# Early slots and gathers for the first two expert pairs, in a block that joins routing and experts

**Profile.** The page is one execution under the profiler, slowest core; times in us unless marked ns, Lnnn a source line. Parts: engine busy times, 40 slices in busy tenths (PEclk is TensorE's granted clock), DMA queues, the critical chain, the costliest instruction groups (busy, mean ns, idle before and its releaser), DMA issues. The chain is left out here.

```text
span 1042.7 us, 14354 instructions
## 1 busy us (share of the span) xinstructions
PE 879.5 (84%) x5710; PEld 623.7 (60%) x5710; DVE 525.3 (50%) x867; ACT 349.9 (34%) x636; POOL 134.7 (13%) x153
## 2 busy tenths in 40 slices
PE   8999999998888877999997777799349997878790
PEld 6888888876666546887785665688323442323230
DVE  5576358926756644637365465542643342222235
ACT  5434224425555554547352243433100110000010
POOL 2000017810000000015032000001011111111000
PEclk9999999999999998999998798899559999889895
DMA  8222042557888668024330354744747999999947
GB/s 283 81 82 81 1 122 74 200 157 267 336 289 292 229 227 328 1 81 162 115 128 14 145 206 178 237 186 178 286 184 319 420 420 420 422 420 422 420 204 280
DMA packets 73238, 231.86 MB, mean 222 GB/s; under 512 B 22352, under 2 KB 22992, under 8 KB 58704
## 3 DMA queue, kind: packets, MB, share of 16 engines
q1 hardware_dynamic: 64048, 220.33, 55.4%
q0 software_dynamic: 4608, 9.45, 2.4%
q10 hardware_dynamic: 4512, 1.12, 0.5%
HBM read 219.47 MB, written 18.74 MB: 228 GB/s over the span
## 5 line engine op out<-in xcount | busy, mean ns | idle before, releaser
L2445 PE MATMUL bank<-gate_up,slot_rows_t 128*64 128x512 f32 x512 | 129.3, 663 | 25.2 <-DMA gate_up<-w_exp_up 23.3
L2445 PEld LDWEIGHTS bank<-gate_up,slot_rows_t 128*64 128x64 f32 x512 | 42.5, 151 | 109.8 <-issue 78.6
L2650 DVE TENSOR_TENSOR slot_rows_t<-bank,g_moe 128x512 f32<-128x512 f32 x32 | 20.7, 686 | 150.4 <-PE bank L2439 150.4
L403 PE MATMUL bank<-in_wh,in_hth 128*128 128x512 f32 x224 | 89.0, 397 | 1.8 <-DVE in_htl L323 1.8
L405 PE MATMUL bank<-in_wh,in_htl 128*128 128x512 f32 x224 | 87.4, 390 | 0.0
L404 PE MATMUL bank<-in_wl,in_hth 128*128 128x512 f32 x224 | 87.3, 390 | 0.0
L1417 PE MATMUL bank<-mid_wh,mid_hth 128*128 128x512 f32 x160 | 64.1, 400 | 5.5 <-DVE mid_wl L1583 5.5
L2459 PE MATMUL bank<-down,hidden_t 128*64 128x512 f32 x256 | 58.5, 597 | 8.4 <-issue 7.3
L2603 ACT ACTIVATE swish<-bank 128x256 f32<-128x256 f32 x16 | 6.1, 384 | 176.1 <-PE bank L2445 176.1
L1418 PE MATMUL bank<-mid_wl,mid_hth 128*128 128x512 f32 x160 | 63.3, 396 | 0.0
L1420 PE MATMUL bank<-mid_wh,mid_htl 128*128 128x512 f32 x128 | 50.9, 397 | 0.0
(11 more groups left out here) (365 smaller groups left out, 1861.3 us busy)
## 6 DMA issues: line engine op xcount, KB each, us to landing
gate_up<-w_exp_gate SPq DMA_DIRECT2D x32, 1024.0 KB, 22.0
gate_up<-w_exp_up SPq DMA_DIRECT2D x32, 1024.0 KB, 24.6
down<-w_exp_down SPq DMA_DIRECT2D x32, 1024.0 KB, 23.0
in_w<-w_in SPq DMA_DIRECT2D x6, 2048.0 KB, 8.2
k_part<-cache_win_k SPq DMA_DIRECT2D x24, 512.0 KB, 5.1
v_part<-cache_win_v SPq DMA_DIRECT2D x24, 512.0 KB, 5.8
k_part<-cache_win_k SPq DMA_DIRECT2D x8, 1024.0 KB, 10.2
v_part<-cache_win_v SPq DMA_DIRECT2D x8, 1024.0 KB, 8.5
```

The costliest lines, as they stand in the source:

```text
L403: pe.matmul(o, hi, wh[b % 2][:, c, :], start=(c == 0), stop=False)
L2445: last = pe.matmul(bank[64 * h:64 * h + 64, :], B.xt[k % 2][:, c, 64 * h:64 * h + 64], B.gu[k % 3][h][:, :, c, :], start=(c == 0), stop=(c ...
```

**Old kernel.**

- median of 3 runs: 1045.92 us (1045.82 to 1049.62)
- the profiled execution: 1044.74 us, span 1042.7 us
- TensorE busy: 879.5 us, 84% of the span
- VectorE busy: 525.3 us, 50%
- ScalarE busy: 349.9 us, 34%
- DMA: 231.86 MB, mean 222 GB/s
- mean granted TensorE clock: 0.929

**Task.**

```python
def one_block(t):
    lg = (t @ w_rg).astype(F32) + b_rg.astype(F32)
    pg = jax.nn.softmax(lg, axis=-1)
    oh_g = jax.nn.one_hot(jnp.argmax(lg, axis=-1), N_GROUPS, dtype=F32)
    p_top = jnp.sum(pg * oh_g, axis=-1)
    le = jnp.einsum('td,gde->tge', t, w_re).astype(F32) + b_re.astype(F32)
    le_sel = jnp.einsum('tge,tg->te', le, oh_g)
    top_v, top_i = lax.top_k(le_sel, TOP_K_IN_GROUP)
    w2 = jax.nn.softmax(top_v, axis=-1) * p_top[:, None]
    ...
    hid = jax.nn.silu(jnp.einsum('td,edf->tef', t, w_eg)) * jnp.einsum('td,edf->tef', t, w_eu)
    return jnp.einsum('tef,efd->td', hid * gate[..., None].astype(hid.dtype), w_ed)
```

**Modification.** The routing becomes a class whose parts run inside the block of the experts, so the boundary between the two is gone, and the engines read the number of overflow pairs only after the 16 regular ones. Right after the ranks, VectorE makes one-hots of the slots of experts 0 to 3 alone, TensorE looks them up, and the first two gathers go out; the slots of all pairs follow later. The two softmax parts of the routing weights come after the masks, the sums over earlier experts are taken by five shifted additions in place of a 32 x 32 table, which drops out of the constants, and one joint look-up serves tokens and output rows. ScalarE instead of VectorE stores the turned rows of the first two pairs, four pieces for each half. TensorE runs twenty matmuls on zeros while the masks are made. The second half of the down weights of pair 2 is asked for when VectorE has read the last constants.

```diff
-               ("ovs", OV), ("ovpairs", NOVP), ("valid", NT), ("token", NT), ("out_row", 2 * NT), ("dump", 1), ("before", NE * NE)):
+               ("ovs", OV), ("ovpairs", NOVP), ("valid", NT), ("token", NT), ("out_row", 2 * NT), ("dump", 1)):
...
+class Route:
...
+        e = m.Z + 25600
+        self.first = [m.at(f"first_slots{k}", e + 2048 + 1024 * k, [NT, P], F32R) for k in range(2)]
+        self.token_r = m.at("token_r", turn + 152, [NT, 2], F32R)
+        self.still = m.at("route_still", e + 1024, [512], F32R)
...
+        self.counts = m.bank[7][:, 0:NE * (NT + 1)].rearrange("p (t e) -> p t e", t=NT + 1)
+        self.index = m.bank[7][:, 256:256 + 2 * NPW]
+        self.first_index = m.bank[0][:, 0:4].rearrange("p (k n) -> p k n", k=2)
...
+    def sync(self, sp):
+        ex = self.m.experts
+        pair_ids = lambda k: [slice(i, i + 1) for i in (2 * k, 2 * k + 1)]
+        sp.dma_start(self.tri[:], self.a["c_tri"]).then_inc(self.tri_in, 16)
+        ex.load_gate_up(sp, 1, pair_ids(1), ex.gate_up_in[1], (0,))
+        ex.load_down(sp, 1, pair_ids(1), ex.down_in[1])
+        ex.load_gate_up(sp, 2, pair_ids(2), ex.gate_up_in[2])
+        ex.load_down(sp, 2, pair_ids(2), ex.down_in[2], (0,))
+        sp.wait_ge(self.consts_read, 1)
+        ex.load_down(sp, 2, pair_ids(2), ex.down_in[2], (1,))
+
+    def gpsimd(self, pool):
+        m = self.m
+        pool.memset(self.still[:].bitcast(F32), 0.0).then_inc(self.still_set, 1)
+        pool.memset(self.ones[:].bitcast(F32), 1.0).then_inc(self.ones_done, 1)
+        pool.memset(self.both[:, NT, :].bitcast(F32), 0.0).then_inc(self.ones_done, 1)
+        pool.wait_ge(m.rows_stored[0], 48)
+        pool.wait_ge(m.rows_stored[1], 32)
+        pool.wait_ge(self.first_indexed, 1)
+        for k in range(2):
+            m.experts.gather(pool, m, k, m.experts.rows[k][:], m.rows_gathered[k])
+        pool.wait_ge(self.indexed, 1)
+
+    def scalar(self, act):
+        e4, v = self.e4, self.v
+        act.wait_ge(self.exp_in, 1)
+        act.activation(e4[0][:, :, 0:NG], e4[0][:, :, 0:NG], ACT.Exp).then_inc(self.exp_out, 1)
+        act.wait_ge(self.exp_in, 2)
+        act.activation(v(2), v(2), ACT.Exp).then_inc(self.exp_out, 1)
+
+    def rank(self, pe):
+        ones, both, counts = self.ones, self.both, self.counts
+        pe.wait_ge(self.still_set, 1)
+        for _ in range(20):
+            pe.matmul(self.m.bank[0][:], self.still[:, 0:P], self.still[:], start=True, stop=True)
+        pe.wait_ge(self.tri_done, 1)
+        pe.wait_ge(self.mask_done, 1)
+        pe.wait_ge(self.ones_done, 2)
+        pe.matmul(counts, ones[:], across(both[:, NT, :], 1, NT + 1), start=True, stop=False)
+        for u in range(NT):
+            pe.matmul(counts[:, u + 1:, :], ones[:], across(both[:, u, :], 1, NT - u), start=False, stop=False,
+                      skip_group_check=True)
+        pe.matmul(counts, self.tri_r[:], both[:], start=False, stop=True).then_inc(self.rank_done, 1)
+
+    def look_up(self, pe):
+        pe.wait_ge(self.oh_done, 1)
+        for k in range(2):
+            for t in range(NT):
+                last = pe.matmul(self.index, self.sa[:, k, t, :], self.pb[:, k, t, :],
+                                 start=(k == 0 and t == 0), stop=(k == 1 and t == NT - 1), skip_group_check=True)
+        last.then_inc(self.ix_done, 1)
+
+    def look_up_first(self, pe):
+
+        for k in range(2):
+            pe.wait_ge(self.first_done, k + 1)
+            for t in range(NT):
+                last = pe.matmul(self.first_index[:, k, :], self.first[k][:, t, :], self.token_r[:, t, :],
+                                 start=(t == 0), stop=(t == NT - 1), skip_group_check=True)
+        last.then_inc(self.first_looked, 1)
+
+    def vector(self, dve):
+        m, v = self.m, self.v
+        v2 = lambda k: self.f[:, 16 + 2 * k:18 + 2 * k, 0:NT]
+        cst, bias = m.route_const, m.router_bias
+        C = lambda n: cst[:, CONST[n]]
+        e4, tmp, mk, both, lgt, rk, big = self.e4, self.tmp, self.mk, self.both, self.lgt, self.rk, self.big
+        link = Chain(dve, self.ch)
...
+        dve.tensor_copy(v(8), v(0)).then_inc(self.exp_in, 1)
+        dve.wait_ge(self.tri_in, 16)
+        dve.tensor_copy(self.tri_r[:], self.tri[:]).then_inc(self.tri_done, 1)
+        link(dve.tensor_tensor(tmp[:, 0].rearrange("p t (g e) -> p t g e", g=NG),
+                               lgt[:, :, NG:].rearrange("p t (g e) -> p t g e", g=NG), over(og, EPG), ALU.mult))
+        sel, d8, o1, o2 = e4[2][:], e4[3][:], e4[4][:], e4[5][:]
+        link(dve.tensor_reduce(sel, tmp[:, 0].rearrange("p t (g e) -> p t e g", g=NG), AX.X, ALU.add))
+        first_best(3, sel, C("key8"), EPG, d8, o1)
+        link(dve.scalar_tensor_tensor(sel, o1, NEG, sel, ALU.mult, ALU.add))
+        first_best(4, sel, C("key8"), EPG, d8, o2)
+        link(dve.tensor_tensor(og, og, over(C("valid"), NG), ALU.mult))
+        for k, o in enumerate((o1, o2)):
+            link(dve.tensor_tensor(mk[:, k].rearrange("p t (g e) -> p t g e", g=NG), over(og, EPG), across(o, 2, NG), ALU.mult))
+        dve.tensor_tensor(both[:, 0:NT], mk[:, 0], mk[:, 1], ALU.add).then_inc(self.mask_done, 1)
+
+        dve.tensor_tensor(v(2), v(4), v(3), ALU.subtract).then_inc(self.exp_in, 1)
+        dve.wait_ge(self.exp_out, 2)
+        link(dve.tensor_reduce(v(1), d4, AX.X, ALU.add))
+        link(dve.reciprocal(v(1), v(1)))
+        link(dve.tensor_scalar(v(5), v(2), 1.0, None, ALU.add))
+        link(dve.reciprocal(v(5), v(5)))
+        link(dve.tensor_tensor(m.wt[:, 0, :], v(5), v(1), ALU.mult))
+        link(dve.tensor_tensor(m.wt[:, 1, :], m.wt[:, 0, :], v(2), ALU.mult))
+        for k in range(2):
+            link(dve.memset(self.sums[k][:, 0:NE], 0.0))
+
+        link(dve.tensor_copy(self.token_r[:], over(C("token"), 2)))
+
+        dve.wait_ge(m.rows_stored[0], 48)
+        dve.wait_ge(m.rows_stored[1], 32)
+        dve.wait_ge(self.rank_done, 1)
+        link(dve.scalar_tensor_tensor(self.first_rank[:], self.counts[:, 0:NT, 0:4], 1.0, both[:, 0:NT, 0:4].bitcast(F32),
+                                      ALU.add, ALU.mult))
+        for k in range(2):
+            dve.tensor_tensor(self.first[k][:].rearrange("p t (e s) -> p t e s", e=2),
+                              across(across(C("iota")[:, 1:SLOT + 1], 1, 2), 1, NT),
+                              over(self.first_rank[:, :, 2 * k:2 * k + 2], SLOT), ALU.is_equal).then_inc(self.first_done, 1)
+        link(dve.tensor_copy(rk[:], self.counts[:, 0:NT, :]))
+        cnt, ov, ovb, ove = (c[:] for c in self.cv)
+        link(dve.tensor_copy(cnt, self.counts[:, NT, :]))
+
+        b8 = tmp[:].rearrange("p k t e -> p (k t e)")[:, 0:NE * 8].rearrange("p (e j) -> p e j", e=NE)
+        link(dve.tensor_tensor(b8, over(cnt, 8), across(C("by64"), 1, NE), ALU.is_gt))
+        link(dve.tensor_reduce(self.sums[0][:, NE:], b8, AX.X, ALU.add))
+        dve.wait_ge(self.first_looked, 1)
+        at = self.first_index[:, :, 0]
+        link(dve.tensor_scalar(self.spare[:, 0:2], at, 0.0, 8192.0, ALU.is_equal, ALU.mult))
+        dve.scalar_tensor_tensor(m.idx[:, 0:2], at, -1.0, self.spare[:, 0:2], ALU.add, ALU.add).then_inc(self.first_indexed, 1)
+        dve.wait_ge(self.first_indexed, 1)
+        link(dve.tensor_copy(ov, self.sums[0][:, NE:]))
...
+        for i in range(5):
+            here, there = self.sums[i % 2], self.sums[(i + 1) % 2]
+            link(dve.tensor_tensor(there[:, NE:], here[:, NE:], here[:, NE - (1 << i):2 * NE - (1 << i)], ALU.add))
+        link(dve.tensor_copy(ove, self.sums[1][:, NE:]))
+        link(dve.tensor_tensor(ovb, ove, ov, ALU.subtract))
...
+        link(dve.tensor_tensor(self.sa[:], each(C("iota")), over(tau, P), ALU.is_equal))
+        link(dve.tensor_tensor(self.ph[:], each(C("pairs")), over(pair, NPW), ALU.is_equal))
+        link(dve.tensor_tensor(self.pb[:, :, :, 0:NPW], self.ph[:], across(over(C("token"), NPW), 1, 2), ALU.mult))
+        dve.tensor_tensor(self.pb[:, :, :, NPW:], self.ph[:], over(C("out_row").rearrange("p (k t) -> p k t", k=2), NPW),
+                          ALU.mult).then_inc(self.oh_done, 1)
...
+        link(dve.tensor_copy(m.novp[0:1, 0:1], big[0:1, 660:661]))
+        dve.sem_inc(self.novp_done, 1)
+        dve.sem_inc(self.consts_read, 1)
+        dve.wait_ge(self.ix_done, 1)
+        for dst, base, lo, done in ((m.idx, 0, 2, self.indexed), (m.out_row, NPW, 0, self.row_done)):
+            at = self.index[:, base + lo:base + NPT]
+            link(dve.tensor_scalar(self.spare[:, lo:], at, 0.0, 8192.0, ALU.is_equal, ALU.mult))
+            dve.scalar_tensor_tensor(dst[:, lo:], at, -1.0, self.spare[:, lo:], ALU.add, ALU.add).then_inc(done, 1)
+            dve.wait_ge(done, 1)
...
+    R = Route(nc, m, a)
+    xt_first = S("first_rows_stored")
     row_in = [m.sem(f"co_rows{t}") for t in range(NT)]
     added, stores = m.sem("co_added"), m.sem("co_stores")
 
     def count(eng):
+        eng.wait_ge(R.novp_done, 1)
```

(192 more changed lines are left out.)

**Predicted.** The expert weight stream, released by the first gate/up product, sets the end. Indices 13 us sooner, rows 12, copies about 1 us dearer: product near 775, 11.5 to 12 earlier, gain reaching the end; 1034 us, range 1029 to 1040.

**Effect.** New time over old: 0.9892, so faster.

| | before | after |
|---|---|---|
| median | 1045.87 us (1044.84 to 1049.62) | 1035.36 us (1035.03 to 1035.82) |
| span of the profiled execution | 1042.7 us | 1033.7 us |

The ratio of after to before is 0.9892, with a 95% interval of 0.9876 to 0.9908: 10.5 us less by the medians. 1034 us were forecast.

The account below looks back on a forecast made before the run.

Parts of the forecast that it names:

- the end moves with the end of that product: Weight stream from 786.6 to 985.0 us: it starts when the first gate/up product frees its buffer, so the kernel's end follows.
- The slot indices of the first pairs: VectorE after the ranks: half-size one-hots, small operations and look-up add about 4 us; indices near 752, 13 us sooner.
- The ranks: Before the slot indices: masks near 746 after moving the softmax parts (about 1.5 us), ranks about 748.2.
- The twenty zero matmuls: TensorE while masks are made: last about 6.3 us, end by 745 to 747, cost the ranks 1 us at most.
- The gather amid the weight loads: Early gather during weight loads of pairs 1 and 2: 8.4 us as in the saturated stretch, plus 1 us of issue.
- The first product: First gate/up product on TensorE: done near 775, 11.5 to 12 us earlier.
- ScalarE's copies: Storing the turned rows: eight small copies cost about 1 us more than the old two operations.
- rows at 761.5: End of the early gather: rows near 761.5 us, 12 us sooner.
- The last half of pair 2's down weights: Load held back until the old chain's end, about 765: it holds up nothing.
- The gain reaches the end: After the first product: the weight stream stays full, so the 11.5 to 12 us gained there reach the kernel's end.
- The way to a slower kernel: Gathers queue behind weight loads, merged block stalls on code, held loads leave stream gaps: about 1052 us; slower 0.03.

**Why the prediction was right.**

**The main cause.** The change made the kernel 10.5 us faster (1045.87 to 1035.36 us) because the product of the first expert pair's rows with its gate and up weights, the first gate/up product, ends 12.07 us sooner (786.58 to 774.51 us). With its end starts the stream of expert weights, which fills the transfers up to the last weights (417 to 420 GB/s, DMA share 1.01 to 1.02). The prediction said that the end moves with the end of that product. In five kernels whose first product ended anywhere from 770.9 to 786.6 us, the last matmul ended 230.0 to 231.3 us after it.

**What of the change made it.** The early slots and gathers (the rows of the first two pairs looked up and fetched ahead of all others) make the larger part. With the joint block alone, and the gathers waiting for the look-up of all pairs, the ratio to the kernel before is 0.9952, with the early slots 0.9892: some 5.0 us and 6.3 us of 1045. The chain from the start of the block to the end of the first product says the same: 47.9 us before, 42.4 with the joint block alone, 35.2 after. The 5.5 us of the joint block are 2.2 up to the indices, 2.7 between indices and turned rows (4.5 us of gather and no boundary), 1.3 of a faster first product, less 0.7 for ScalarE's smaller copies. The early slots bring the indices another 11.9 us forward, give 4.2 back to a slower gather and 0.5 to the first product.

**The indices.** The slot indices of the first pairs were forecast near 752 us and stood at 752.13. The ranks, forecast for 748.2, were ready at 748.14. The twenty zero matmuls took 7.56 us where 6.3 were put down: they were priced by 32 matmuls of which a part ran at the upper clock (0.74 from 778 to 786.6 us in the kernel before), and ran themselves at the lower one (0.50 from 739 to 745 us). They ended at 747.38, 0.9 us after the masks: within the 1 us allowed.

**The gather amid the weight loads.** The prediction priced the early gather by those of the full stretch at 8.4 us, so that 13 us of lead at the indices would become 12 at the rows. It took 8.63 us, and the lead went from 13.4 to 11.9. That the other loads are its price was shown by holding a part of them back: 4.88 us, and 1030.41 us for the kernel. While the gather was under way, 3.28 MB of weights moved in the changed kernel and 1.36 MB with the loads held back. The Trainium skill, page "DMA: Bandwidth & Descriptors", section "Queues, rings and completion order", says that each DMA engine takes turns between the queues that have work for it, packet by packet. The trace agrees in so far as the gather neither passes the loads nor waits for all of them: it landed at 761.76, while the transfers stayed full (413 GB/s) up to 765.

**The first product, where luck came in.** The sum took it at its old length of 10.00 us; it took 9.15. With rows 0.3 us later than forecast and ScalarE's copies at 0.7 us more in place of 1, that unforeseen 0.85 us made the end 774.51 where the parts of the sum give 775.35 (rows at 761.5, then 2.85 and 1 for turning and copying, then 10.00). It covered a part of what was lost behind.

**The zero matmuls.** The prediction counted them as harmless, and as no part of the gain. They do lift the clock: 0.93 from 745 to 750 us where it was 0.50 before. Without them the chain is 1.6 us longer and the kernel took 1035.78 us, which the timing cannot tell from 1035.36. From 755 to 760 us the clock is at 0.50 again; TensorE does nothing there (0.00 us busy) while the gather is under way. The first product took 10.00 and 10.05 us in the two kernels without zero matmuls and 8.68, 9.15 and 9.32 in the three with them. As the clock had fallen in between, how they would reach it is not shown.

**The last half of pair 2's down weights.** The change holds it back until VectorE has read its constants, and it was asked for at 765.6 us; the first product ended at 774.5, so nothing waited for it, as forecast.

**What was mis-sized.** "The gain reaches the end" was too round. Of 12.07 us at the first product, 11.02 are left at the last matmul (1016.60 to 1005.58) and 9.0 at the end of the profiled span. The first loss, 1.05 us, goes with a gather that the prediction did not look at, that of pair 2. Its issue in the kernel before and in the changed one:

```profile
776.50 0.99 POOL L2392 DMA_INDIRECT slot_rows<-moe_rows_dram,slot_token  x1 [7.38 <-PE bank L2439]
```

```profile
777.84 0.98 POOL L2432 DMA_INDIRECT slot_rows<-moe_rows_dram,slot_token  x1 [22.13 <-DVE slot_token L2394]
```

Before, it ran during the first product, in nearly idle transfers (31 GB/s from 778 to 786.6 us). In the changed kernel it needs the look-up of all pairs, which stands behind that product in TensorE's order, so it moves into the full stream. In the 210 us after the first product, gathers and scatters carry 8.16 MB where they carried 7.89, and the weights are 0.34 MB behind (79.16 against 79.50), an estimated 0.8 us at 420 GB/s. The five kernels divide the same way: the last matmul ends 231.05 to 231.25 us after the first product in the three with early slots, and 230.02 and 230.15 in the two without. No run moved this gather alone, so that cause is argued and not shown.

GpSimd's last two scatters, of the kernel before and then of the changed one, show half of the second loss, 2.0 us behind the last matmul:

```profile
1013.44 0.97 POOL L2433 DMA_INDIRECT slot_out_dram<-slot_out,slot_out_row  x1 [10.67 <-DVE slot_out L2670]
1018.11 0.97 POOL L2433 DMA_INDIRECT slot_out_dram<-slot_out,slot_out_row  x1 [3.69 <-DVE slot_out L2670]
```

```profile
1002.43 0.97 POOL L2476 DMA_INDIRECT slot_out_dram<-slot_out,slot_out_row  x1 [11.89 <-DVE slot_out L2736]
1008.10 0.97 POOL L2476 DMA_INDIRECT slot_out_dram<-slot_out,slot_out_row  x1 [4.70 <-DMA slot_out_dram<-slot_out,slot_out_row]
```

Before, the last scatter waits for VectorE's copy of the result; after, for the scatter ahead of it, which took 4.84 us to land where it took 3.5 before: 1.0 us more. All four kernels with the joint block show this wait, with 26.1 us from last matmul to end before and 27.1 to 28.4 us in them. The loads of the combine take another 0.9 us longer (10.87 against 9.98 us). Why the transfers of the tail are slower was not tried and stays open.

**The way to a slower kernel.** The prediction put it at about 1052 us, without a sum: gathers that queue behind all the weight loads, stalls of the merged block on its code, and gaps in the stream. The first gather landed 3 us before the loads had drained. The second took 10.8 us and landed about when they had, but its rows were wanted only after the first product. The merged block shows no stall of note: its first vector operation comes 3.45 us after the one ahead of it, as in the kernel before, and up to the end of the first product the longest stretch of the chain in which an engine waited for nothing that the profile shows is 0.58 us.

**What to carry to other kernels.**

Where a full stream of loads ends the kernel, look for what releases its first transfer and shorten the chain up to there; 16.4 us less of it, from the kernel before to the one with loads held back, were worth 13.1 us of span here (1042.7 to 1029.6). Make what the first iterations need alone, ahead of the general case, and read its price from a row in which the same transfer runs under the same traffic. Loads that are not needed soon can be asked for after the small transfer on the critical chain: that was worth another 4 to 5 us here. And ask what moves behind the part that was brought forward: here it was a third gather, which went from idle transfers into the full stream.

**What was not expected of the hardware.**

The same first product of 32 matmuls took 8.68 to 10.05 us in five kernels. It begins at the lower level of the granted clock (1.2 GHz, 0.50) and ends at the upper one (2.4 GHz, 1.00), and the rise did not come at the same distance from its start: in the changed kernel, where the product began at 765.36 us, the clock was 0.54 from 765 to 770 us and 1.00 from 770 to 774.5; in the kernel before, where it began at 776.58 us, it was 0.50 up to 778 and 0.74 from there to 786.6:

```profile
774.00:778.00 4.00, 3.12 (x12) 1.88 (x13) 1.38 (x2) 0.00 (x0) 0.99 (x1) 0.50 0.78 266
778.00:786.60 8.60, 8.60 (x31) 2.64 (x27) 0.00 (x0) 0.00 (x0) 0.00 (x0) 0.74 0.11 31
```

What sets the distance was not tried. And two gathers of the same rows, issued at the same moment (753.13 and 753.15 us), took 8.63 and 4.88 us, with 6 MB of weight loads already asked for ahead of the faster one and 9 MB ahead of the slower. Transfers that are busy are not by themselves the price: the faster one was issued into full ones too (475 GB/s from 753 to 754 us), but 1.36 MB of weights moved until it landed, against 3.28 MB.
